# Twelve projections with both operand parts in one matmul, in a hybrid decoder block

**Profiler page.** One profiled execution on the slowest core, in us unless ns is written; L12 is line 12 of the kernel. 1 busy time (PEld: TensorE's weight loads), 2 busy tenths in 40 slices (PEclk: granted clock), 3 DMA queues, 4 the chain that ended last, 5 costly groups with the idle time before them and its releaser, 6 DMA issues.

```text
span 2620.3 us, 35803 instructions
## 1 busy us (share of the span) xinstructions
PE 2313.2 (88%) x13097; PEld 2021.1 (77%) x13097; DVE 2027.9 (77%) x2622; ACT 1304.2 (50%) x2085; POOL 669.9 (26%) x339
## 2 busy tenths in 40 slices
PE   8999999999999999999999865456329999999997
PEld 7988889999988888889989765445227777777775
DVE  7786556667655745664467999989999999999999
ACT  4555544445544543444355324887645444444444
POOL 1000000000000000010001577878853343344431
PEclk9999999999999999999999987766659999999999
DMA  7444666554565555564457999999979999999997
GB/s 225 152 131 145 192 193 177 161 160 135 182 210 180 192 184 187 174 209 153 145 181 266 363 392 410 421 406 406 407 301 412 421 422 421 421 421 421 421 420 308
DMA packets 273975, 729.10 MB, mean 278 GB/s; under 512 B 21192, under 2 KB 164768, under 8 KB 215856
## 3 DMA queue, kind: packets, MB, share of 16 engines
q1 hardware_dynamic: 226432, 385.65, 42.8%
q0 software_dynamic: 46912, 340.81, 31.8%
q10 hardware_dynamic: 496, 0.84, 0.1%
HBM read 725.14 MB, written 2.10 MB: 278 GB/s over the span
## 4 chain that ended last, share of the span: by engine, by line
PE 60%; DMA 18%; DVE 15%; ACT 4%; issue 2%; POOL 2%; DVEq 0%; ACTq 0%; POOLq 0%
PE bank L429 20%; PE bank L451 18%; PE bank L478 10%; DVE b_u_ring L2368 7%; DMA b_v_raw<-in_peer_v 7%; DMA b_late_row<-in_peer_v,b_idx_all 4%; DMA b_late_row<-in_peer_u,b_idx_all 4%; PE bank L1824 3%; DMA b_u_ring<-in_peer_u,b_idx_all 2%; POOL b_u_ring L880 2%; PE bank L1836 2%; ACT b_distances L1280 2%; DVE b_late_row L2446 1%; PE bank L1613 1%; DVE b_hN L2453 1%
## 5 line engine op out<-in xcount | busy, mean ns | idle before, releaser
L415 DVE TENSOR_TENSOR b_w_both<-b_raw,b_w_both 128x1024 fp32r<-128x1024 f32 x464 | 564.5, 1235 | 421.5 <-ACT b_w_both L410 420.4
L410 ACT ACTIVATE b_w_both<-b_raw 128x1024 fp32r<-128x1024 f32 x464 | 483.7, 1057 | 539.6 <-PE bank L429 215.2
L880 POOL DMA_INDIRECT b_u_ring<-in_peer_u,b_idx_all x192 | 395.0, 2057 | 144.6 <-DVE b_dots L2368 53.6
L1824 PE MATMUL bank<-b_v_hi,b_e_parts 128*128 128x512 f32 x1536 | 385.0, 397 | 33.2 <-DVE b_e_parts L2434 20.1
L1364 ACT ACTIVATE b_v_hi<-b_v_raw 128x1024 fp32r<-128x1024 f32 x254 | 255.1, 1052 | 307.1 <-DVE b_v_lo L2429 155.5
L2368 DVE CUSTOM_DVE_ANT_0 b_u_ring<-b_u_ring,b_xnN 128x2048 f32<-128x2048 f32 x172 | 391.9, 2287 | 12.7 <-DMA b_u_ring<-in_peer_u,b_idx_all 12.7
L1824 PEld LDWEIGHTS bank<-b_v_hi,b_e_parts 128*128 128x128 f32 x1536 | 283.1, 188 | 123.1 <-issue 34.2
L429 PE MATMUL bank<-b_w_both,b_act_both 128*128 128x512 f32 x1536 | 353.7, 390 | 0.0
L429 PEld LDWEIGHTS bank<-b_w_both,b_act_both 128*128 128x128 f32 x1536 | 287.3, 188 | 59.3
L451 PE MATMUL bank<-b_act_both,b_w_both 128*128 128x256 f32 x2688 | 330.0, 284 | 0.0
L451 PEld LDWEIGHTS bank<-b_act_both,b_w_both 128*128 128x128 f32 x2688 | 325.3, 192 | 1.6 <-issue 1.3
(11 more groups left out here) (326 smaller groups left out, 2512.6 us busy)
## 6 DMA issues: line engine op xcount, KB each, us to landing
b_v_raw<-in_peer_v SPq DMA_DIRECT2D x128, 1024.0 KB, 11.6
b_raw<-in_w_in SPq DMA_DIRECT2D x208, 512.0 KB, 3.8
b_raw<-in_w_proj_dsa SPq DMA_DIRECT2D x32, 512.0 KB, 3.7
b_raw<-in_w_proj_gla SPq DMA_DIRECT2D x32, 512.0 KB, 4.1
b_raw<-in_w_xk SPq DMA_DIRECT2D x32, 512.0 KB, 3.5
b_raw<-in_w_out SPq DMA_DIRECT2D x32, 512.0 KB, 3.4
b_raw<-in_w_xv SPq DMA_DIRECT2D x32, 512.0 KB, 4.1
b_raw<-in_w_xq SPq DMA_DIRECT2D x32, 512.0 KB, 3.4
```

Source lines behind the costliest of these rows:

```text
L410: act.activation(w_hi[:, q], raw[:, UQ * c + q], ACT.Copy).then_inc(w_high, 1)
L415: dve.tensor_tensor(w_lo[:, q], raw[:, UQ * c + q], w_hi[:, q].bitcast(F32), ALU.subtract).then_inc(w_split, 1)
L880: pool.indirect_dma_start(u_ring[:, s], None, u_rows, bass.IndirectOffsetOnAxis(ap=idx_all[:, at:at + 1], axis=0)).then_inc(u_landed[s], 16)
L1824: mm = pe.matmul(value_bank(e is E_SHARED, v, m), e_parts[:, j // BATCH % 2, j % BATCH, e], v_hi[:, v_place(i), c:c + BANK], start=False, ...
```

**Starting point.**

- median of 3 runs: 2622.35 us (2617.98 to 2622.91)
- the profiled execution, its time: 2622.0 us
- the profiled execution, its span: 2620.3 us
- TensorE (PE) busy: 2313.2 us, 88%
- VectorE (DVE) busy: 2027.9 us, 77%
- ScalarE (ACT) busy: 1304.2 us, 50%
- mean granted clock of TensorE: 0.941
- chain that ended last, by engine: PE 60%, DMA 18%, DVE 15%, ACT 4%

**Task.**

```python
def reference(x, mem, positions, ...):
    a = rms_norm(h, norm_mix_g[l])
    (g_q, g_k, g_v, g_r, ...) = split_cols(a @ w_in[l])
    # gated linear attention, 4 heads, dk 256, dv 512
    o_a = gla_chunked(g_q, g_k, g_v, log_a)
    o_a = rms_norm(o_a, gla_head_norm_g[l]).reshape(B, S, -1) * jax.nn.silu(g_r)
    y_a = o_a @ w_proj_gla[l]
    ...                                   # sparse attention branch gives y_b
    h = h + (sigmoid(gate_a) * y_a + sigmoid(gate_b) * y_b) @ w_out[l]
    # cross-attention, 4 heads of 512
    h = h + memory_cross_attention(rms_norm(h, norm_x_g[l]), rms_norm(mem, norm_mem_g[l]), w_xq, w_xk, w_xv, w_xo)
    h = h + peer_ffn(rms_norm(h, norm_ffn_g[l]), ...)
    return rms_norm(h, norm_final_g)
```

**Modification.** Twelve projections go from `multiply` to `multiply_twin`: query and key (`twin_qk`) and swish gate (`twin_r`) of the four gated heads, and the four query projections of cross-attention (`twin_xq`). ScalarE copies the first sum out of each bank and VectorE adds the second; for the swish gate ScalarE then applies Silu to the added result. Both halves of the swish gate use bank 5 for their second tile, so the second half waits for the first one to be read before that tile. `head_sums`, which writes bank 5 too, waits for the gate's last read, and in heads 1 to 3 it stands behind the third quarter of the next head's first half; it stood behind the first quarter. Cross-attention's logits use bank 2 alone, its turned probabilities bank 4 (bank 5 for the last head). Two semaphores are merged into one.

```diff
+    twin = [twin_of(0, 4), twin_of(1, 5)]
+    twin_qk = [twin_of(0, 2), twin_of(1, 3)]
+    twin_r = [twin_of(0, 5), twin_of(1, 5)]
+    twin_xq = [twin_of(0, 3), twin_of(1, 5)]
...
-    def multiply_twin(pe, p, c, both, before=None, behind={}, freed=None):
+    def multiply_twin(pe, p, c, both, before=None, behind={}, freed=None, banks=twin, ahead={}):
...
+                    if wide and q == 0 and n in ahead:
+                        ahead[n]()
...
-                        mm = pe.matmul(twin[c][n] if wide else twin[c][n][:, 0], *pair, start=wide and first,
+                        mm = pe.matmul(banks[c][n] if wide else banks[c][n][:, 0], *pair, start=wide and first,
...
             def evac_qk(p, c):
...
-                act.activation((qg, kg)[c], proj[c], ACT.Copy, scale=(DK ** -0.5, 1.0)[c]).then_inc(bank_free[c], 1)
+                for n in range(2):
+                    ins = act.activation((qg, kg)[c][:, n], twin_qk[c][n][:, 0], ACT.Copy, scale=(DK ** -0.5, 1.0)[c])
+                ins.then_inc(sem("half_copied"), 1)
...
             def evac_r(p, c):
                 multiplied(act, p, c)
-                act.activation(swish[:, 2 * c:2 * c + 2], proj[c], ACT.Silu).then_inc(bank_free[c], 1)
+                if c == 0:
+                    wait(act, sem("gla_operand"), h)
+                for n in range(2):
+                    ins = act.activation(swish[:, 2 * c + n], twin_r[c][n][:, 0], ACT.Copy)
+                ins.then_inc(sem("half_copied"), 1)
+                act.wait_ge(sem("r_added"), h * 2 + c + 1)
+                act.activation(swish[:, 2 * c:2 * c + 2], swish[:, 2 * c:2 * c + 2], ACT.Silu).then_inc(bank_free[c], 1)
...
             pe.wait_ge(sem("gla_rstd"), h * 2 + 1)
+            pe.wait_ge(bank_free[1], (h + 1) * 3 + GL)
             pe.matmul(bank[5][:, 0:T], ones[:, 0:P], rstd, start=True, stop=True).then_inc(sem("gla_sums"), 1)
...
-                multiply(pe, p, c, act_hi, act_lo, freed=p - 1 if first else p,
-                         behind={0: lambda: head_sums(h - 1)} if c == 0 and not first else {})
+                multiply_twin(pe, p, c, act_both, freed=p - 1 if first else p, banks=twin_qk,
+                              behind={2: lambda: head_sums(h - 1)} if c == 0 and not first else {})
...
-            multiply(pe, p + 2, 0, act_hi, act_lo, freed=p + 1)
+            multiply_twin(pe, p + 2, 0, act_both, freed=p + 1, banks=twin_r)
             scores(6, 9)
-            multiply(pe, p + 2, 1, act_hi, act_lo, freed=p + 1)
+            multiply_twin(pe, p + 2, 1, act_both, freed=p + 1, banks=twin_r,
+                          ahead={1: lambda: pe.wait_ge(bank_free[0], p + 3)})
...
-            multiply(pe, XQ + h, 0, att_hi, att_lo, freed=XQ - 2 if h == 0 else None)
+            multiply_twin(pe, XQ + h, 0, att_both, freed=XQ - 2 if h == 0 else None, banks=twin_xq, ahead=values_out_of(0, h))
...
-            multiply(pe, XQ + h, 1, att_hi, att_lo, freed=XQ - 2 if h == 0 else None,
-                     behind={2: lambda h=h: cross_turn(h - 1)} if h >= 1 else {})
+            multiply_twin(pe, XQ + h, 1, att_both, freed=XQ - 2 if h == 0 else None, banks=twin_xq, ahead=values_out_of(1, h),
+                          behind={2: lambda h=h: cross_turn(h - 1)} if h >= 1 else {})
...
+            def r_added(p, c):
+                dve.wait_ge(sem("half_copied"), h * 4 + c + 3)
+                for n in range(2):
+                    x = swish[:, 2 * c + n]
+                    ins = dve.tensor_tensor(x, x, twin_r[c][n][:, 1], ALU.add)
+                ins.then_inc(sem("r_added"), 1)
...
             split_low(dve, p + 2, 1)
+            r_added(p + 2, 0)
             levels_added(6, 9)
             split_low(dve, p + 3, 0)
+            r_added(p + 2, 1)
```

More of the change, by code:

```diff
@@ L367, in hybrid_block, with twin_of @@
     proj = [bank[c].rearrange("p (n t) -> p n t", n=2) for c in range(2)]
-    twin = [[bank[c + 4 * n].rearrange("p (s t) -> p s t", s=2) for n in range(2)] for c in range(2)]
+    def twin_of(*banks):
+        return [bank[n].rearrange("p (s t) -> p s t", s=2) for n in banks]
+    twin = [twin_of(0, 4), twin_of(1, 5)]
+    twin_qk = [twin_of(0, 2), twin_of(1, 3)]
+    twin_r = [twin_of(0, 5), twin_of(1, 5)]
+    twin_xq = [twin_of(0, 3), twin_of(1, 5)]
     w_landed = [sem(f"w_landed{s}") for s in range(2 * UQ)]
@@ L482, in multiply_twin, with turned_bank @@
                 behind[q]()
+    def turned_bank(h):
+        return 5 if h == XH - 1 else 4
     def multiplied(eng, p, c):
@@ L925, in _ @@
         copy_in(act, "x", hT, range(7))
-        act.wait_ge(sem("x_summed"), 1)
-        act.activation(stat[:, 0:2], gsum[:, 4:6], ACT.Sqrt, scale=1.0 / D, bias=const(EPSC)).then_inc(sem("x_root"), 1)
+        act.wait_ge(sem("x_rstd"), 1)
+        act.activation(stat[:, 0:2], gsum[:, 4:6], ACT.Sqrt, scale=1.0 / D, bias=const(EPSC)).then_inc(sem("x_rstd"), 1)
         copy_in(act, "x", hT, range(7, 8))
@@ L1166, in cross_exp @@
                 n = 2 * (h % 2) + t
-                ins = act.activation(px[:, h % 2, t], bank[2 + h % 2][:, t * T:(t + 1) * T], ACT.Exp, scale=XD ** -0.5,
+                ins = act.activation(px[:, h % 2, t], bank[2][:, t * T:(t + 1) * T], ACT.Exp, scale=XD ** -0.5,
                                      bias=negmax[:, n:n + 1], accum_out=psums[:, n:n + 1])
@@ L1172, in cross_copy_turned @@
             act.wait_ge(sem("cross_turned"), h + 1)
-            act.activation(pxT[:, h % 2], bank[4 + h % 2].rearrange("p (m t) -> p m t", m=2), ACT.Copy
+            act.activation(pxT[:, h % 2], bank[turned_bank(h)].rearrange("p (m t) -> p m t", m=2), ACT.Copy
                            ).then_inc(sem("cross_probsT"), 1)
@@ L1186, in evac @@
                 wait(act, sem("cross_scored"), h - 1)
-                act.activation(qx[:, h % 2, 2 * c:2 * c + 2], proj[c], ACT.Copy).then_inc(bank_free[c], 1)
+                for n in range(2):
+                    ins = act.activation(qx[:, h % 2, 2 * c + n], twin_xq[c][n][:, 0], ACT.Copy)
+                ins.then_inc(sem("half_copied"), 1)
                 if c == 0:
@@ L1676, in cross_logits @@
                 for k in range(4):
-                    mm = pe.matmul(bank[2 + h % 2][:, t * T:(t + 1) * T], qx[:, h % 2, k, t * P:(t + 1) * P], kcT[:, 4 * h + k],
+                    mm = pe.matmul(bank[2][:, t * T:(t + 1) * T], qx[:, h % 2, k, t * P:(t + 1) * P], kcT[:, 4 * h + k],
                                    start=(k == 0), stop=(k == 3))
@@ L1684, in cross_turn @@
                 for t in range(TT):
-                    mm = pe.transpose(bank[4 + h % 2][:, m * T + t * P:m * T + (t + 1) * P], px[:, h % 2, t, m * P:(m + 1) * P],
+                    mm = pe.transpose(bank[turned_bank(h)][:, m * T + t * P:m * T + (t + 1) * P], px[:, h % 2, t, m * P:(m + 1) * P],
                                       ident)
@@ L1697, in cross_values, with values_out_of @@
             mm.then_inc(sem("cross_out"), 1)
+        def values_out_of(c, h):
+            return {1: lambda: pe.wait_ge(bank_free[1], XQ - 1 + c)} if h == 0 else {}
         operand_ready(pe, "h2")
         for h in range(XH):
-            multiply(pe, XQ + h, 0, att_hi, att_lo, freed=XQ - 2 if h == 0 else None)
+            multiply_twin(pe, XQ + h, 0, att_both, freed=XQ - 2 if h == 0 else None, banks=twin_xq, ahead=values_out_of(0, h))
             if h >= 2:
@@ L1935, in _ @@
         link(ins)
-        dve.tensor_reduce(gsum[:, 4:6], gsum[:, 0:4].rearrange("p (t n) -> p t n", t=TT), AX.X, ALU.add).then_inc(sem("x_summed"), 1)
-        dve.wait_ge(sem("x_root"), 1)
+        dve.tensor_reduce(gsum[:, 4:6], gsum[:, 0:4].rearrange("p (t n) -> p t n", t=TT), AX.X, ALU.add).then_inc(sem("x_rstd"), 1)
+        dve.wait_ge(sem("x_rstd"), 2)
         link(dve.reciprocal(stat[:, 2:4], stat[:, 0:2]))
@@ L2152, in levels_added, with qk_added @@
                         link(ins)
+            def qk_added(p, c):
+                dve.wait_ge(sem("half_copied"), h * 4 + c + 1)
+                for n in range(2):
+                    x = (qg, kg)[c][:, n]
+                    ins = dve.scalar_tensor_tensor(out=x, in0=twin_qk[c][n][:, 1], scalar=(DK ** -0.5, 1.0)[c], in1=x,
+                                                   op0=ALU.mult, op1=ALU.add)
+                ins.then_inc(bank_free[c], 1)
             p = h * 3 + GL
-            evacuating(dve, split_low, p, nothing)
-            dve.wait_ge(bank_free[1], p + 1)
+            evacuating(dve, split_low, p, qk_added)
+            for c in range(2):
+                dve.wait_ge(bank_free[c], p + 1)
             levels_ahead(0, 3)
@@ L2228, in halves_added @@
         def halves_added(done, c, out):
-            dve.wait_ge(sem("half_copied"), done)
+            dve.wait_ge(sem("half_copied"), 4 * GLA_H + done)
             for n in range(2):
@@ L2266, in cross_max @@
             m = negmax[:, 2 * (h % 2):2 * (h % 2) + 2]
-            link(dve.tensor_reduce(m, bank[2 + h % 2].rearrange("p (t m) -> p t m", t=TT), AX.X, ALU.max))
```

(6 more changed lines are left out.)

**After the run.** The kernel needs nearly the same time, 0.46% more.

The changed kernel takes 2635.53 us (median of 5 runs, 2633.88 to 2638.32), the kernel before 2622.35 us (2617.98 to 2626.34): a ratio of 1.0046, 95% interval [1.0028, 1.0063], so 13.2 us slower. The profiled execution took 2638.3 us, the longest of the five.

A forecast was written before the change was run, and what follows sets the result against it. TensorE was taken to bound the kernel from index queries to last attention query; -10.2 + 14.7 + 1.7 + 2.8 = +9.0 us, taken as +9.5, gave 2631.9 us, range 2619 to 2638; slower 0.70.

The forecast's parts named there:

- what the product holds up: Gated heads: ScalarE splits the second half's weights only after the gate's high part, first ready 8.4 us after the ones-product starts.
- The stand: TensorE, behind the third quarter at three gated-head boundaries: stands about 5.2 us, 4.9 more than before, 14.7 us in all.
- the clock: TensorE in the stands: perhaps a little more if the clock drops, taking the sum from +9.0 to +9.5 us.
- the savings: Twelve projections in stages where TensorE ends last: 0.85 us less each, 10.2 us in all.
- the small waits: 4.5 us: swish gate's second half waiting for its bank, 0.7 us four times, and late squares at the fourth boundary.
- the last boundary: Fourth boundary, where the ones-product stays: squares come about 1.7 us later behind the new copy and add.

**Why the prediction was right, and where its sum was off.**

The forecast was slower, 2631.9 us in a range of 2619 to 2638; 2635.5 us came. The main cause is the move of the ones-product (`head_sums`) from behind the first to behind the third quarter of the next head's first half: TensorE then stands idle until the second half's weights are split, and runs at half of its clock for some time after it. The move by itself, in the kernel before, cost 17.2 us (2640.4 beside 2623.1 us); the twelve changed projections with the product left in its old place took 2619.4 us beside 2623.1 us. Together these are some 13.4 us, against the measured 13.2 us.

**Right: what the product holds up.** The prediction read from the trace that ScalarE, working in program order, writes the gated head's high part before it splits the weights of the next head's second half, and that the first of these weights is ready 8.4 us after the ones-product starts. It is ready 8.3 us after it in the changed kernel too. With the product behind the third quarter TensorE has one quarter left, 2.8 us, and then stands. The stand was put at 4.9 us more than before three times, 14.7 us; it measured 4.55, 4.91 and 4.90 us against 0.32 us before, 13.4 us more.

**Too small: the clock.** The prediction gave "perhaps a little more" to a lower clock of TensorE in the stands and took 0.5 us into the point. It cost about 7.9 us, more than half as much as the stands. The rows of the changed kernel show the granted clock at 1.00 up to the stand and at 0.50 (1.2 of 2.4 GHz) for 5.6 to 5.9 us behind it, and 64 matmuls that take 11.25 us elsewhere took 13.84 to 13.94 us. With 18 matmuls that nobody reads put into the stand the clock stayed at 1.00 and the same 64 took 11.28 us, though the weights came no earlier (8.3 us after the ones-product, as without them). So the cost belongs to the standing and not to late weights. The Trainium skill ("TensorE: Matmul & The Clock Gate", Part 1) says that the activity gate passes either half or all of the clock's pulses, never a share between; the traces agree: behind the third stand the rows stand at 0.50 from 664.39 to 670.00 us and at 1.00 from 670.40 us, and at 0.80 in the window that holds both.

The trace of the kernel before could have shown this: behind a wait of 3.02 us that began at 133 us the granted clock averages 0.55 over 5.3 us, with shorter waits in them, and the next half projection, which begins at 0.50, took 12.64 us where the one after it took 11.76.

```profile
136.05 0.46 PE L1524 MATMUL bank<-b_kdT,b_qbuf 128*128 128x128 f32 x2 [3.02 <-DVE b_qbuf L1975]
...
141.34 12.64 PE L451 MATMUL bank<-b_act_both,b_w_both 128*128 128x256 f32 x96
...
136.00:141.30 5.30, 3.86 (x14) 2.65 (x15) 4.45 (x16) 3.33 (x10) 0.00 (x0) 0.55 0.00 0
141.34:142.00 0.66, 0.66 (x5) 0.66 (x4) 0.66 (x1) 0.66 (x2) 0.00 (x0) 0.50 0.00 0
```

(Timeline of TensorE in the kernel before, and two windows of it; the third number from the end of a window's line is the granted clock.)

**Too large: the savings.** 0.85 us for each of twelve projections, 10.2 us, came from four projections back to back, set against twice a half that has another kind of work around it. Like against like, 192 matmuls of 256 columns take 23.03 us and the new form's 128 take 22.32 us: 0.71 us, 8.5 us for twelve. In cross-attention, where the queries wait for nothing, the four gave 2.7 us.

**About right in sum: the small waits.** The swish gate's second half was to wait 0.7 us for its shared bank, four times 2.8 us. The prediction's own times (VectorE done at 624.63, two adds of 0.4 us, a Silu of 0.60 us) add up to 626.0 and not 626.3, so to 0.4 us. The trace shows 0.18 to 0.24 us of idle time; with what the break costs around it, the half takes 11.72 to 11.79 us where 0.35 us less than 11.6 was to be had, 0.47 to 0.55 us each, 2.1 us. At the last boundary 1.7 us were forecast, for squares that come late to the ones-product. 1.0 us came, and in another place: the gate's Silu, now behind a copy and an add, ends at 734.39 us, and the next projection, which waits for the bank that this Silu frees, starts at 734.49 us, after 1.21 us of idle time; the ones-product after it then waits for nothing, where it waited 0.42 us before. The profile names no releaser there, so this is read from the order of the two times (the first line is ScalarE's, the second TensorE's).

```profile
733.76 0.63 ACT L1095 ACTIVATE b_swish<-b_swish 128x512 f32<-128x512 f32 x1 [1.41 <-DVE b_swish L2143]
734.49 2.96 PE L435 MATMUL bank<-b_w_both,b_act_both 128*128 128x512 f32 x12 [1.21 <-issue]
```

By the measured sizes (savings, stands, clock, swish gates, last boundary), in the stretch from the first gated head to the end of cross-attention's queries: -8.5 + 13.4 + 7.9 + 2.1 + 1.0 = +15.9 us; the traces give +16.0 us, and the medians of whole runs 13.2 us. What left the point low was the clock, by 7.4 us, and the savings counted too high, by 1.7 us; the stands and small waits, forecast 2.7 us too long together, hid part of it. The direction was earned by the mechanism. That the point came within 3.6 us of the median was in part luck: in the stretch itself the forecast was 6.5 us low, and the medians differ by 2.8 us less than that stretch does.

**What to carry to other kernels.**

When a small product is moved to a later place on one engine, follow its result through every engine that works in program order: what stands behind the result's consumer there, here the next weights' split, moves with it. Put the move's length against the slack of that chain (here the weights were ready 0.65 us before TensorE needed them, and the product moved by about 5 us) before counting what the change saves.

A stand of TensorE costs more than its length when the clock falls with it: here 4.8 us of standing brought 2.6 us of slower work behind it. Price both, and take the price from a stretch of the same kernel at the lower clock.

Count the gain of a new form of matmul between stretches that have the same neighbours.

**What the runs showed of the hardware.**

- Six stands of 4.5 to 4.9 us, in two kernels, were each followed by a stretch at a clock of 0.50; it began within the stand in five, and in one (4.48 us, the first boundary of the kernel before with the move alone) 0.5 us behind it. Behind stands of 1.30 us and of 0.45 to 0.81 us it stayed at 1.00.
- Behind the stand the half-rate stretch was 5.6 to 5.9 us where matmuls of 512 and 256 columns in turn followed, and 3.4 to 4.2 us where matmuls of 256 columns did; it cost 2.6 us and 1.5 to 1.8 us. Why the lengths differ is open: no run varies the columns alone, and they differ between like stands too.
- At full clock a matmul of 512 columns takes about 0.23 us (18 in 4.27 us, with the end of the last), and one of 256 columns about 0.12 us (192 in 23.03 us). Two operand parts in one matmul thus saved 3% of a projection and not a third, though the number of matmuls fell by a third: the columns stay the same, 6144 for a quarter (24 x 256 before, 8 x 512 and 8 x 256 after).
